# Making the context half of four query tiles ahead of the second block's other rows

**Profile.** One profiled execution on the slowest core, in us unless ns is written; L12 is line 12 of the kernel. 1 busy time (PEld: TensorE's weight loads), 2 busy tenths in 40 slices (PEclk: granted clock), 3 DMA queues, 4 the chain that ended last, 5 costly groups with the idle time before them and its releaser, 6 DMA issues.

```text
span 1986.2 us, 23104 instructions
## 1 busy us (share of the span) xinstructions
PE 1699.7 (86%) x9658; PEld 857.4 (43%) x9658; DVE 611.1 (31%) x1394; ACT 347.2 (17%) x852; POOL 55.5 (3%) x51
## 2 busy tenths in 40 slices
PE   5999998898999999899999989889998766665654
PEld 3844674343444574333333323256564433232322
DVE  1157839713100773412223113140443211110101
ACT  2112226403110561100000000021441000000000
POOL 0000200010010000000000000000000000000000
PEclk9999999999999999999999999989998988788888
DMA  8241339955221103489999999921327999999996
GB/s 335 106 170 49 121 127 390 394 234 217 85 83 77 43 1 128 171 358 428 427 428 427 428 428 427 427 98 57 127 79 287 429 426 428 426 427 427 427 427 262
DMA packets 39098, 538.05 MB, mean 271 GB/s; under 512 B 4330, under 2 KB 4714, under 8 KB 6612
## 3 DMA queue, kind: packets, MB, share of 16 engines
q1 hardware_dynamic: 37860, 530.71, 64.3%
q0 software_dynamic: 1136, 5.88, 0.8%
HBM read 535.52 MB, written 1.05 MB: 270 GB/s over the span
## 4 chain that ended last, share of the span: by engine, by line
PE 42%; issue 25%; DMA 10%; DVE 4%; DVEq 1%; ACT 1%; POOL 0%; POOLq 0%; ACTq 0%
PE bank L600 40%; DMA mem<-in_moe 9%; PE bank L610 2%; DMA mem<-in_ada_w 1%; DVE mem L1342 1%; DVEq L1339 1%; DMA mem<-in_w_out 1%; POOL mem L2312 0%; DVE mem L1807 0%; DVE mem L1624 0%; ACT mem L2016 0%; ACT mem L1997 0%; DVE mem L1645 0%; DVE mem L1657 0%; DVE mem L1565 0%
## 5 line engine op out<-in xcount | busy, mean ns | idle before, releaser
L600 PE MATMUL bank<-mem 128*32 128x256 f32 (+11 forms) x8842 | 1583.1, 498 | 257.9 <-DMA mem<-in_moe 166.4
L600 PEld LDWEIGHTS bank<-mem 128*32 128x32 f32 (+4 forms) x8842 | 765.9, 148 | 1017.1 <-issue 703.0
L2016 ACT ACTIVATE mem<-bank 128x512 f32<-128x512 f32 (+5 forms) x269 | 132.6, 504 | 1067.4 <-PE bank L600 734.1
L1807 DVE TENSOR_TENSOR mem<-mem,bank 128x512 f32<-128x512 f32 (+1 forms) x32 | 17.8, 556 | 497.6 <-PE bank L600 497.6
L1824 DVE TENSOR_TENSOR mem<-bank,mem 32x512 f32<-32x512 f32 (+1 forms) x128 | 71.1, 555 | 225.3 <-PE bank L600 224.0
L610 PE MATMUL bank<-mem 128*128 128x128 f32 x760 | 121.3, 288 | 20.1 <-DVE mem L1807 4.9
L610 PEld LDWEIGHTS bank<-mem 128*128 128x128 f32 x760 | 88.3, 147 | 86.4 <-issue 45.0
L1475 DVE SCALAR_TENSOR_TENSOR mem<-mem 128x256 f32<-128x256 f32 x160 | 86.9, 543 | 10.4 <-issue 1.1
L1997 ACT ACTIVATE mem<-mem 128x1024 f32<-128x1024 f32 x22 | 23.1, 1052 | 198.1 <-DVE mem L1565 153.5
L1342 DVE TENSOR_SCALAR mem<-bank,mem 128x128 f32<-128x128 f32 (+2 forms) x136 | 45.7, 406 | 24.2 <-PE bank L610 24.2
L1971 ACT ACTIVATE mem<-bank 128x256 f32<-128x256 f32 (+2 forms) x54 | 19.7, 396 | 175.8 <-PE bank L600 175.8
(11 more groups left out here) (181 smaller groups left out, 513.2 us busy)
## 6 DMA issues: line engine op xcount, KB each, us to landing
mem<-in_moe SPq DMA_DIRECT2D x192, 2048.0 KB, 34.9
mem<-in_ada_w SPq DMA_DIRECT2D x24, 2048.0 KB, 10.8
mem<-in_w_in SPq DMA_DIRECT2D x10, 2048.0 KB, 7.8
mem<-in_w_ada SPq DMA_DIRECT2D x6, 2048.0 KB, 12.4
mem<-in_even_w_in SPq DMA_DIRECT2D x6, 2048.0 KB, 10.5
mem<-in_w_out SPq DMA_DIRECT2D x4, 2048.0 KB, 9.1
mem<-in_odd_w_in SPq DMA_DIRECT2D x3, 2048.0 KB, 19.8
mem<-in_even_w_out SPq DMA_DIRECT2D x2, 2048.0 KB, 7.6
```

The source lines that it names most:

```text
L600: return nc.tensor.matmul(o, lhsT, rhs, start=start, stop=stop, skip_group_check=True)
L2016: took(name, S.activation(o, i, func))
```

**Old kernel.**

| | before |
|---|---|
| median of 3 runs | 1992.04 us |
| the profiled execution's own time | 1988.59 us |
| span of the profile | 1986.2 us |
| mean granted TensorE clock | 0.945 |
| PE busy | 1699.7 us (86%) |
| DVE, ACT, POOL busy | 611.1, 347.2, 55.5 us |
| chain that ended last | PE 42%, issue 25%, DMA 10%, DVE 4% |

**Computes.**

```python
def first_block(...):
    ...
    x = x + gate[:, None] * (x_mix @ w_out[i])
    return rmsnorm(x, final_norm_w)

def second_block(x, c, ctx, c_ctx, ada_w, ada_b, ...):
    xc = ctx
    ...
        mods = jnp.split(silu_c @ ada_w[l] + ada_b[l], 6, axis=-1)      # and the same of c_ctx
        h = rms_norm(x, norm_mix[l]) * (1.0 + sc1) + sh1
        hc = rms_norm(xc, norm_mix[l]) * (1.0 + sc1c) + sh1c
            y, yc = even_layer(h, hc, even_w_in[i], even_w_out[i], ...)
    ...

def even_layer(h, hc, w_in, w_out, ...):
    aq, ak, av, nq, nk, nv = split_cols(h @ w_in, widths)
    aqc, akc, avc, nqc, nkc, nvc = split_cols(hc @ w_in, widths)
    ...
```

**Patch.** The context rows are loaded after the first `w_out` chunk has been used instead of ahead of it, and squared, rooted and scaled (`norm2c`) by themselves. Behind the third `w_out` chunk TensorE transposes them (`norm_half(2, 1)`) and does modulation step 27. Behind the fourth it does step 28, then the context's half of the four query tiles (`qc0`, `qc1`), then the transposes of `x` (`norm_half(2, 0)`) and step 29. The four query tiles that follow then have 256 columns instead of 512, and the first of them waits tile by tile for the scaled rows. The load of the first `even_w_in` chunk goes ahead of that of the last modulation chunk; the two exchange their slots.

```diff
--- before.py
+++ after.py
@@ -240,9 +240,11 @@
             chunk(f"w_out{i}", "w_out", i, D)
             if i == 1:
                 chunk("ada2.8", "ada_w1", 8, 512)
-        for i in range(21, 24):
+        for i in range(21, 23):
             chunk(f"ada{i // 12 + 1}.{i % 12}", f"ada_w{i // 12}", i % 12, 512)
-        for i in range(6):
+        chunk("even0", "even_w_in", 0, 512)
+        chunk("ada2.11", "ada_w1", 11, 512)
+        for i in range(1, 6):
             chunk(f"even{i}", "even_w_in", i, 512)
         for i in range(2):
             chunk(f"even_out{i}", "even_w_out", i, D)
@@ -265,7 +267,8 @@
             place[name], fill_no[name] = s, fills[s]
 
         for name, _ in chunks[:N_PRE0]:
-            put(name, turn % 3)
+
+            put(name, (turn + {"even0": 1, "ada2.11": -1}.get(name, 0)) % 3)
             turn += 1
 
         PIECES = 6 * EXPERTS
@@ -401,7 +404,7 @@
         chunk_freed = {}
 
 
-        NORM_TILES = [4, 2, 4, 4, 4, 2, 2]
+        NORM_TILES = [4, 2, 2, 4, 4, 2, 2]
         NORM_SUM = [sum(NORM_TILES[:i + 1]) for i in range(7)]
 
 
@@ -561,11 +564,12 @@
         kr_copied = sem("kr_copied")
         res_done = sem("res_done")
         router_pad = sem("router_pad")
+        ctx_sums, ctx_xn = sem("ctx_sums"), sem("ctx_xn")
         d_squared = sem("d_squared")
         gain0_done, na_masked = sem("gain0_done"), sem("na_masked")
         part_used, ada_used = sem("part_used"), sem("ada_used")
 
-        POW = ["norm0", *(f"norm1.{j}" for j in range(2)), "norm2", "diff_a", "diff_b", *(f"norm3.{j}" for j in range(4)), "norm4", "lat", "ret",
+        POW = ["norm0", "norm2c", *(f"norm1.{j}" for j in range(2)), "norm2", "diff_a", "diff_b", *(f"norm3.{j}" for j in range(4)), "norm4", "lat", "ret",
                *(f"norm5.{j}" for j in range(2)), "norm6"]
         NORM_A = {0: 0, 2: 1, 3: 2, 4: 3, 5: 4}
         NORM_B = {0: (0, 0), 2: (1, 0), 3: (1, 2), 4: (2, 0), 5: (2, 2)}
@@ -676,9 +680,20 @@
                 wait_took(pe, f"nT{n}.6")
                 wait_took(pe, f"nT{n}.7")
 
-            def feature_major(t, w, c0, mw, n0, n1, o=None, p0=0):
+            def norm_half(n, i):
+
+                for k in range(4):
+                    t = B.open(f"nT{n}{'ab'[i]}.{k}", "act" if k % 2 else "dve")
+                    for q in range(2):
+                        for j in range(2):
+                            last = tr(t.ps[:, SEQ * q + P * j:SEQ * q + P * j + P], xn[:, 2 * i + j, P * (2 * k + q):P * (2 * k + q) + P])
+                    B.close(t, last)
+
+            def feature_major(t, w, c0, mw, n0, n1, o=None, p0=0, half=None):
                 o = t.ps[p0:p0 + mw, 0:n1 - n0] if o is None else o
                 for kt in range(KT):
+                    if half is not None and kt % 2 == 0:
+                        wait_took(pe, f"nT{half}.{kt // 2}")
                     last = mm(o, w[:, kt, c0:c0 + mw], hT[:, kt, n0:n1], kt == 0, kt == KT - 1)
                 return last
 
@@ -919,6 +934,10 @@
                     else:
                         last.then_inc(part_used, 1)
                         chunk_freed[f"w_out{i}"] = (part_used, i + 1)
+                    if i == 2:
+                        pe.wait_ge(ctx_xn, 2)
+                        norm_half(2, 1)
+                        ada_rows(27)
                     if i == 1:
                         ada_rows(26)
                         for k in (10, 11, 16, 17):
@@ -927,11 +946,19 @@
 
             project_block1()
 
-            for k in range(27, 30):
-                ada_rows(k)
-
-
-            norm_T(2)
+            ada_rows(28)
+
+            w = use("even0")
+            wait_took(pe, "nT2b.2")
+            wait_took(pe, "nT2b.3")
+            for h in range(2):
+                t = B.open(f"qc{h}", "act")
+                for i in range(2):
+                    last = feature_major(t, w, P * (2 * h + i), P, SEQ, TOK, o=t.ps[:, SEQ * i:SEQ * i + SEQ])
+                B.close(t, last)
+            pe.wait_ge(xn_done, NORM_SUM[2])
+            norm_half(2, 0)
+            ada_rows(29)
             pe.wait_ge(arena_in["rope"], 16)
 
             def rotate(name, m):
@@ -944,7 +971,7 @@
                 if m == 0:
                     w = use(f"even{i // 4}")
                 t = B.open(f"{name}{m}", "act")
-                B.close(t, feature_major(t, w, P * m, P, 0, TOK))
+                B.close(t, feature_major(t, w, P * m, P, 0, SEQ if name == "q" else TOK, half=None if i else "2a"))
                 if m == 3:
                     done_with(f"even{i // 4}")
                 if i:
@@ -1402,6 +1429,16 @@
                 for kt in range(0, KT, 2):
                     modulate(n, f"nT{n}.{kt}", kt, hT)
 
+            def norm_half(n, i):
+                s, v = NORM_B[n]
+                for k in (0, 2):
+                    ps = arrive(dve, f"nT{n}{'ab'[i]}.{k}")
+                    for q in range(2):
+                        c = 2 * (2 * k + q) + i
+                        last = scaled(hT[:, 2 * k + q, SEQ * i:SEQ * i + SEQ], ps[:, SEQ * q:SEQ * q + SEQ], norm_a[:, NORM_A[n], c:c + 1],
+                                      ada_col[s][:, v, c:c + 1], ALU.mult, ALU.add)
+                    took(f"nT{n}{'ab'[i]}.{k}", last)
+
 
             dve.wait_ge(consts_in, 16 * N_CONST_DMAS)
             lam_p = R("diff_lambda")
@@ -1574,11 +1611,12 @@
                         else:
                             V.tensor_scalar(x_rows[n == 5][:, j, :], xres[:, j, :], rstd[:, j:j + 1], None, ALU.mult).then_inc(xn_done, 1)
 
+            dve.wait_ge(ctx_sums, 2)
+            scaled(meansq[:, 2:4], ssq[:, 2:4], 1.0 / D, EPS, ALU.mult, ALU.add).then_inc(ms_done, 1)
+            norm_half(2, 1)
             residual("o1_", 2, lambda j: gate_1, 1)
             norm_rows(2)
-
-
-            norm_T(2)
+            norm_half(2, 0)
             dve.wait_ge(arena_in["rope"], 16)
             dve.wait_ge(pool_zero, 4)
             for i in range(8):
@@ -1982,8 +2020,8 @@
             S.activation(lam_b[:, 2:4], lam_b[:, 0:2], ACT.Exp).then_inc(lam_exp, 1)
 
             def squares(n, done=None, before=0, sums_of=None):
-                for j in (2, 3, 0, 1) if n == 2 else range(NORM_TILES[n]):
-                    if n == 2 and j < 2:
+                for j in range(NORM_TILES[n]):
+                    if n == 2:
                         act.wait_ge(xn_done, NORM_SUM[0] + j + 1)
                     if done is not None:
                         act.wait_ge(done, before + 2 * j + 2)
@@ -2010,6 +2048,16 @@
                         last = S.activation(hT[:, kt, SEQ * i:SEQ * i + SEQ], ps[:, SEQ * i:SEQ * i + SEQ], ACT.Identity,
                                             scale=norm_a[:, NORM_A[n], 2 * kt + i:2 * kt + i + 1], bias=ada_col[sh][:, v, 2 * kt + i:2 * kt + i + 1])
                     took(f"nT{n}.{kt}", last)
+
+            def norm_half(n, i):
+                sh, v = NORM_B[n]
+                for k in (1, 3):
+                    ps = arrive(act, f"nT{n}{'ab'[i]}.{k}")
+                    for q in range(2):
+                        c = 2 * (2 * k + q) + i
+                        last = S.activation(hT[:, 2 * k + q, SEQ * i:SEQ * i + SEQ], ps[:, SEQ * q:SEQ * q + SEQ], ACT.Identity,
+                                            scale=norm_a[:, NORM_A[n], c:c + 1], bias=ada_col[sh][:, v, c:c + 1])
+                    took(f"nT{n}{'ab'[i]}.{k}", last)
 
             def take(name, o, i, func=ACT.Copy):
 
@@ -2118,26 +2166,32 @@
                             take("ag1", ada_row, arrive(act, "ag1")[:, :])
             pair_squares(10)
             pair_squares(11)
+            act.wait_ge(ctx2_in, 16)
+            for j in range(2, 4):
+                S.activation(xn[:, j, :], xres[:, j, :], ACT.Square, accum_out=ssq[:, j:j + 1]).then_inc(ctx_sums, 1)
+            act.wait_ge(rstd_done, POW.index("norm2c") + 1)
+            for j in range(2, 4):
+                S.activation(xn[:, j, :], xres[:, j, :], ACT.Identity, scale=rstd[:, j:j + 1]).then_inc(ctx_xn, 1)
+            norm_half(2, 1)
             squares(1, res_done)
-
-
-            act.wait_ge(ctx2_in, 16)
             squares(2)
-            other_rows(2)
+            act.wait_ge(pool_zero, 4)
+            for h in range(2):
+                ps = arrive(act, f"qc{h}")
+                for i in range(2):
+                    copy(qz[0][0:64, 2 * h + i, SEQ:TOK], ps[0:64, SEQ * i:SEQ * i + SEQ])
+                    last = copy(qz[1][64:128, 2 * h + i, SEQ:TOK], ps[64:128, SEQ * i:SEQ * i + SEQ])
+                took(f"qc{h}", last)
+            norm_half(2, 0)
             act.wait_ge(mm_done, tiles["col17"].no)
             take("ag2", ada_row, arrive(act, "ag2")[:, :])
-            norm_T(2)
-            act.wait_ge(pool_zero, 4)
             for i in range(8):
                 name, m = "qk"[i // 4], i % 4
                 ps = arrive(act, f"{name}{m}")
                 if i >= 2:
                     prev = "qk"[(i - 2) // 4] + f"r{(i - 2) % 4}"
```

(13 more changed lines are left out.)

**After the run.** New time over old: 0.9956, so close to no change.

The changed kernel took 1981.53 us (median of 5 runs, 1978.32 to 1986.04) against 1990.84 us before: a ratio of 0.9956, 95% interval 0.9934 to 0.9977. Run twice more beside the kernel before, it came to 0.9969 (0.9956 to 0.9983) and 0.9966 (0.9951 to 0.9981). All three intervals hold a gain of 0.34%, which is 6.8 us. The profiled execution took 1986.04 us, the longest of the five, with a span of 1984.2 us, 2.0 us shorter than before, and a mean granted clock of 0.942.

The account below looks back on a forecast made before the run. TensorE was taken to bound the time. From the third w_out chunk's end to the fourth query tile's end, terms summed to 45.1 us before and 37.4 after; 7.5 us were taken off: 1992.0 - 7.5 = 1984.5 us, range 1979 to 1990.

Parts of the forecast that it names:

- The hole of 17.6 us between the last w_out product and the first query tile: TensorE, fourth w_out chunk to first query tile: 17.56 us of modulation steps, idling, slow clock and transposes, to take query work.
- The norm ends about 9 us behind the fourth w_out chunk: Norm of the first block's result: ends inside the 15.5 us of step 28 and the context's half of query work.
- The last modulation chunk is asked for 17 us before it is needed: Load of the last modulation chunk: needs 7.8 us and is asked for 17 us later, so it is in time.
- Three modulation steps at 1.75 us: TensorE after the third w_out chunk: steps 27 to 29 at full clock, 1.75 us each.
- The small terms: Same TensorE stretch: two half sets of transposes at about 1.9 us, half a microsecond for banks, 0.3 for the last scaling.
- The sum's own totals for this stretch: End of third w_out chunk to end of fourth query tile, beside the fourth chunk: 45.1 us before, 37.4 after.
- Half the columns of four query tiles cost 13.8 us: Query tiles on TensorE: the context's half takes 13.8 us, the other half 13.8, of 27.5 for all four.
- The gain reaches the end: Expert loads behind wait for tiles of this same chain, so the 7.5 us should show in the whole time.
- The way to the slower side: Context load 18 us longer: TensorE idles 13 us, loses 1.7 more, about 1999 us; slower by over 0.5% given 0.07.

**Why the prediction was right, and where its terms were off.**

The forecast was 1984.5 us, a gain of 7.5 us from 1992.04; measured were 1981.53 us against 1990.84, a ratio of 0.9956 (0.9934 to 0.9977), and 0.9969 and 0.9966 in two repeats. The main cause: TensorE had too little work while the first block's result was summed, rooted and scaled for the second block's norm, and the change gives it query work that doesn't need this result. Before, the norm ended some 11 us behind the fourth `w_out` chunk, and a wait of 4.2 us for the load of a modulation chunk, with a slow step behind it, covered part of that time. From the third `w_out` chunk to the first attention score the kernel took 217.62 us before and 210.87 us after, in both usable profiles of the changed kernel: 6.75 us.

- *The hole of 17.6 us between the last w_out product and the first query tile is filled.* Right. With the query work alone put back behind the norm, TensorE idled 7.22 us, the 16 transposes behind it ran at a granted clock of 0.50, that stretch grew by 9.76 us, and the kernel took 1989.19 us against 1989.30 before the change, no faster (0.9999, 0.9986 to 1.0013). A granted clock of 0.50 is the lower level of 1.2 GHz, and it came right behind idling. The Trainium skill, in "TensorE: Matmul & The Clock Gate", Part 1, says that activity is what releases a throttled clock, between 1.2 and 2.4 GHz; the trace agrees, with 16 transposes at 3.67 us behind the idling and 1.75 us without it.
- *The norm ends about 9 us behind the fourth w_out chunk, inside the context's half of the query tiles.* Right. The chunk's slot came free at 464.34 and the norm ended at 473.33, 9.0 us behind it and 6.7 us before it was wanted.
- *The last modulation chunk is asked for 17 us before it is needed.* Right: asked for at 464.34, its step began at about 481.9. That the wait for this chunk was not itself the price was shown by the new places of loads and steps alone: the wait went, one of 9.14 us for the norm took its place, and the kernel took 1994.51 us (1.0019, 1.0008 to 1.0030).
- *Three modulation steps at 1.75 us.* This term was mis-sized. In the changed kernel steps 27 and 28 took, and then step 29 (line, what, count, busy us in all, mean ns, idle us before):

```profile
L604 PE MATMUL bank<-mem 128*32 128x512 f32 x32 | 3.8, 599 | 0.0
```
```profile
L604 PE MATMUL bank<-mem 128*32 128x512 f32 x18 | 2.8, 598 | 0.0
```

Together 6.6 us against 5.25 in the sum. Step 29 carries a product with the bias rows besides, so it has 18 records and not 16. The rows of before already had its price: 4.40 us at a granted clock of 0.61 is about 2.7 us at full clock. The small terms came out some 0.4 us cheaper together (the wait for a bank was 0.22 us, where half a microsecond stood in the sum). The sum's own totals for this stretch, 45.1 us before and 37.4 after, differ by 7.7 and not 7.5; from there to the measured 6.75 is 0.9 us, and the steps are what took it.

- *Half the columns of four query tiles cost 13.8 us.* The context's half took 2 x 6.84 = 13.7.
- *The gain reaches the end, since the expert loads wait for tiles of this chain.* This is not settled. The forecast didn't see that the attention stage, from the first score to the first matmul of its output projection, would take 111.28 and 110.96 us in the two profiles against 109.21 before, with 10 us at a mean granted clock of 0.83. Behind that stage the traces have the changed kernel ahead by 4.7 and 5.0 us only (6.75 less 2.07 and 1.75). From there to the end the two profiles took 1229.4 and 1225.5 us and the one before 1227.9, so single profiles scatter too much to follow the rest. The whole 6.75 us would be a ratio of 0.9966 and 4.8 us one of 0.9976; both lie in all three intervals.
- That the measured time came so near is partly luck. Of the 3.0 us between 1984.5 and 1981.53, 1.2 are the kernel before, which came to 1990.84 beside the changed one and not 1992.04. The median gain of 9.3 us in this first comparison is more than the traces account for; the repeats were 4.6 and 7.4 us under the kernel before beside them. The loss in the attention stage had no term in the sum.
- *The way to the slower side: the context lands late and holds up the fourth w_out chunk.* It didn't come about: the rows landed 9.9 us after their issue, their scaled form was ready at 438.0, and the transposes began at 446.18, 8.2 us later, where the forecast had counted on about 5.
- What the forecast left out is that the query work needs its own weights in time. In the changed kernel the first query chunk was asked for at 450.44 and landed 9.3 us later, some 6 us before the query work began at 466.1. With the load order undone alone, it was asked for at 466.64, TensorE waited 12.2 us for it, and the kernel took 1994.97 us (1.0026, 1.0013 to 1.0039).

**What to carry to other kernels.**

When an engine waits for a chain of small steps on other engines, look for work whose inputs are ready and move it into that wait; then see that the weights of that work are asked for early enough, or it waits for them instead (12.2 us here). Before taking away the wait that a profile names, see which wait would end next: here the load of a chunk hid the norm, and with the load's wait alone taken away the kernel was slower by 0.19%. Idle time of a few microseconds costs more than itself where the clock falls with it: 7.2 us of idling cost about 9.1. Price a step by its own row: the last modulation step had more records than the two that the sum was made from.

**What the runs showed of the hardware.**

The granted clock dipped to a mean of 0.83 over 10 us early in the attention, in three profiles of two kernels (the changed one twice, and the one with its load order undone) and not in the profiles of three others (before, query work put back, new places of loads and steps alone) whose TensorE work there is the same. It came each time in the same place behind the same short waits: 12 records of 512 columns took 4.34 us instead of 2.72 (timeline of the changed kernel, then of the kernel before).

```profile
656.29 4.34 PE L604 MATMUL bank<-mem 128*128 128x512 f32 x12
```
```profile
661.90 2.72 PE L600 MATMUL bank<-mem 128*128 128x512 f32 x12
```

Inside the 10 us the clock was at its lower level for a part and not at 0.83 throughout, as a window of the changed kernel shows (columns as in the windows above):

```profile
656.20:659.40 3.20, 3.20 (x6) 1.43 (x5) 2.64 (x7) 1.68 (x5) 0.00 (x0) 0.50 0.00 0
```

From the first score on, TensorE had been busy 8.23 of 10 us with the dip to come and 8.23 without it. So the same work met the lower clock in some profiles and not in others, with a loss of about 2 us; what sets it is open.
